# A transformer step on one core: projections, convolution and V weights taken in halves, more buffers for the first and last expert tiles

## The diff under test

- The Z tiles go in the order c_a half 0, c_b half 0, c_a half 1, c_b half 1, and then the others as before. Sigmoid and product are done for each half.
- The first 15 taps of half 0 are done on their own, each in two column pieces of 512; the next 16 alternate with the first 16 taps of half 1; the last 15 taps of half 1 are again alone and in pieces.
- The V weights are loaded and split in two halves of k instead of two halves of columns; both low parts are made by VectorE, and GpSimd's remaining constants wait for them. The transposes of the tap and state rows go behind the third tile. The conv state has its own semaphore.
- The layer norm's variance and the head norms begin one unit later; the layer norm's deviation lies in the other pool tile.
- In the experts, tile 1 has its own buffer for its turned rows, and its turning stands ahead of the first gate product. The last tile's down weights go into the (then free) gate weights' buffer, its result into other PSUM banks, and its scaling is shared by ScalarE and VectorE.

```diff
+Z_ORDER = (ZCA, ZCB, ZCA + 1, ZCB + 1, ZFQ, ZFQ + 1, ZFK, ZFK + 1, ZQ, ZQ + 1, ZK, ZK + 1, ZG, ZG + 1, ZPU, ZPU + 1)
...
-        lstd = m.Z[:, ZPU, :]
+        lstd = m.Z[:, ZPU + 1, :]
...
-        SIG_AT, TAIL_AT, MEAN_AT, VAR_AT, NORM_AT = 2 * PER, 2 * PER + 4, 36, 38, 37
+        SIG_AT = (filled(ZCB), filled(ZCB + 1))
+        TAIL_AT, MEAN_AT, VAR_AT, NORM_AT = SIG_AT[1] + 4, 36, 39, 38
...
-        splits = [(wv_hi[:, :, c], wv_lo[:, :, c], wv[:, :, c]) for c in (slice(0, W), slice(W, 2 * W))]
+        splits = [(wv_hi[:, c], wv_lo[:, c], wv[:, c]) for c in (slice(0, KC // 2), slice(KC // 2, KC))]
...
-                for c, src in ((0, GV), (W, FV)):
-                    e.dma_start(wv[:, :, c:c + W], w_rows[:, :, src:src + W]).then_inc(wv_in, 16)
+                for p in range(2):
+                    k = slice(p * KC // 2, (p + 1) * KC // 2)
+                    for c, src in ((0, GV), (W, FV)):
+                        e.dma_start(wv[:, k, c:c + W], w_rows[:, k, src:src + W]).then_inc(wv_half[p], 16)
...
+                e.wait_ge(w_lo, 2)
                 constants_rest(e, m, consts)
                 for i, (hi, lo, whole) in enumerate(splits):
-                    if i == 1:
+                    if i < 2:
                         continue
...
-                        e.activation(y, y, ACT.Sigmoid).then_inc(sig, 1)
+                        e.activation(y[:, c], y[:, c], ACT.Sigmoid).then_inc(sig, 1)
...
+                def tap_alone(k, c):
+                    tap(k, c, 0, SEQ // 2)
+                    tap(k, c, SEQ // 2, SEQ)
+                    e.drain()
+                gated(0)
+                for k in range(TAPS - 1, TAPS - 1 - ALONE, -1):
+                    tap_alone(k, 0)
+                gated(1)
+                for k in range(TAPS - 1 - ALONE, -1, -1):
+                    tap(k, 0)
+                    tap(k + ALONE, 1)
+                    e.drain()
+                for k in range(ALONE - 1, -1, -1):
+                    tap_alone(k, 1)
...
+                    if t == 2:
+                        turn_rows()
...
+                        if t == 0 and k % (KC // 2) == 0:
+                            e.wait_ge(w_lo, 2 * k // KC + 1)
...
+                def high_down_last(s, c):
+                    e.wait_ge(m.d_in[c], 16 * s + 16)
+                    e.wait_ge(gate_mm, 2 * s + 2)
+                    e.copy(wd_last[:, half_e(c)], m.wd[:, half_e(c)]).then_inc(down_hi, 1)
...
+                high_turned(1, hgT1_hi)
                 high_up(0)
+                high_gate(1)
                 act_silu(0, 0)
-                high_gate(1)
-                high_turned(1)
...
+                high_down_last(2 * n - 1, 1)
+                high_down_last(2 * n - 1, 0)
+                high_he(2 * n - 1, 1)
                 take_y(2 * n - 2, 0, n - 1)
-                high_he(2 * n - 1, 1)
-                high_down(2 * n - 1, 1)
-                high_down(2 * n - 1, 0)
-                take_y(2 * n - 1, 1, n - 1)
+                e.activation(yo[:, 1, 0:512], ps[:, 0, :], ACT.Copy, scale=gate_col[1][:, 0:1]).then_inc(y_half, 1)
...
                 turn(0, 0, 0)
+                turn(1, 1, 0)
                 gate_up(0, 0)
-                turn(1, 1, 0)
                 turn_he(0, 0)
-                gate_up(1, 1)
+                gate_up(1, 1, hgT1_hi, hgT1_lo)
...
-                down(2 * n - 1, 1)
+                e.wait_ge(he_lo, 2 * n)
+                for c in (1, 0):
+                    down_half(2 * n - 1, 1, c, wd_last, 0)
```

More of the change, by code:

```diff
@@ L53 @@
 Z_GROUPS = (GQ, GK, GG, FQ, FK, CA, CB, PU)
-Z_ORDER = (5, 6, 3, 4, 0, 1, 2, 7)
 ZQ, ZK, ZG, ZFQ, ZFK, ZCA, ZCB, ZPU = range(0, 16, 2)
+Z_ORDER = (ZCA, ZCB, ZCA + 1, ZCB + 1, ZFQ, ZFQ + 1, ZFK, ZFK + 1, ZQ, ZQ + 1, ZK, ZK + 1, ZG, ZG + 1, ZPU, ZPU + 1)
 FROW = 32
@@ L244, in projections @@
         std_ready, normed, turned, ht_ready, ht_read = sem("std_ready"), sem("normed"), sem("turned"), sem("ht_ready"), sem("ht_read")
-        x_in, wv_in, small_in = m.x_in, m.wv_in, m.small_in
+        x_in, wv_in, small_in, cst_in = m.x_in, m.wv_in, m.small_in, m.cst_in
         w_hi, w_lo = sem("w_hi"), sem("w_lo")
@@ L256, in projections @@
         consts, g1_in, tap_in = sem("consts"), sem("g1_in"), sem("tap_in")
+        wv_half = [wv_in, sem("wv_half")]
         w_rows = m.w_in[0].rearrange("(p k) n -> p k n", k=KC)
         NZ = len(Z_ORDER)
-        PER = 2 * NCH
-        ALL = NZ * PER + NCH
+        ALL = NZ * NCH + NCH
         cols = lambda n: slice(n * CH, (n + 1) * CH)
-        filled = lambda tile: (Z_ORDER.index(tile // 2) + 1) * PER
-        SIG_AT, TAIL_AT, MEAN_AT, VAR_AT, NORM_AT = 2 * PER, 2 * PER + 4, 36, 38, 37
+        filled = lambda tile: (Z_ORDER.index(tile) + 1) * NCH
+        SIG_AT = (filled(ZCB), filled(ZCB + 1))
+        TAIL_AT, MEAN_AT, VAR_AT, NORM_AT = SIG_AT[1] + 4, 36, 39, 38
         fox_norms = [(z, g, n) for z, g in ((ZFQ, m.fqg8[:]), (ZFQ + 1, m.fqg8[:]), (ZFK, m.fkg[:]), (ZFK + 1, m.fkg[:]))
@@ L269, in projections @@
         NN = len(fox_norms)
-        assert NORM_AT >= filled(ZFK) and NORM_AT + NN < ALL and VAR_AT + 1 < (NZ - 1) * PER
-        tapped = [(k, c) for k in reversed(range(TAPS)) for c in range(2)]
-        splits = [(wv_hi[:, :, c], wv_lo[:, :, c], wv[:, :, c]) for c in (slice(0, W), slice(W, 2 * W))]
+        PU_AT = filled(ZPU)
+        assert NORM_AT >= filled(ZFK + 1) and NORM_AT + NN < ALL and VAR_AT + 1 < PU_AT
+        ALONE = TAPS // 2
+        splits = [(wv_hi[:, c], wv_lo[:, c], wv[:, c]) for c in (slice(0, KC // 2), slice(KC // 2, KC))]
         splits += [(wsm_hi[:], wsm_lo[:], wsm[:])]
-        splits += [(wz_hi[:, f % 2], wz_lo[:, f % 3], wz[:, f % 3]) for f in range(2 * NZ)]
+        splits += [(wz_hi[:, f % 2], wz_lo[:, f % 3], wz[:, f % 3]) for f in range(NZ)]
         with nc.Block() as block:
@@ L292, in _ @@
                     e.dma_start(xt[t % 4][0:r, :], src).then_inc(x_in[t % 4], 16)
-                for f in range(2 * NZ):
-                    c = Z_GROUPS[Z_ORDER[f // 2]] + f % 2 * P
+                for f in range(NZ):
+                    c = Z_GROUPS[Z_ORDER[f] // 2] + Z_ORDER[f] % 2 * P
                     if f >= 3:
@@ L316, in _ @@
                 for g in range(2):
-                    e.dma_start(cst[:, g, :], m.state_conv[0, g * (DEC_B // 2):(g + 1) * (DEC_B // 2)].rearrange("b t c -> (b t) c")).then_inc(small_in, 16)
+                    e.dma_start(cst[:, g, :], m.state_conv[0, g * (DEC_B // 2):(g + 1) * (DEC_B // 2)].rearrange("b t c -> (b t) c")).then_inc(cst_in, 16)
                 e.memset(wsm[:], 0.0)
@@ L355, in _ @@
                     square(t)
-                e.wait_ge(wv_in, 32)
-                high(0)
-                high(1)
+                for p in range(2):
+                    e.wait_ge(wv_half[p], 32)
+                    high(p)
                 square(2)
@@ L363, in _ @@
                     if t == NT - 3:
-                        e.wait_ge(small_in, 64)
+                        e.wait_ge(small_in, 32)
                         high(2)
@@ L373, in _ @@
                     e.wait_ge(z_done, n + 1)
-                    if n < NZ * PER:
-                        z = 2 * Z_ORDER[n // PER] + n % PER // NCH
-                        if n == (NZ - 1) * PER:
+                    if n < NZ * NCH:
+                        z = Z_ORDER[n // NCH]
+                        if n == PU_AT:
                             e.wait_ge(l_scaled, NCH)
@@ L381, in _ @@
                         e.copy(m.ZS[:, cols(n % NCH)], ps_z[0:FROW + H, n % 4, 0:CH]).then_inc(z_out, 1)
-                    if n % NCH == NCH - 1 and n // NCH + 2 < 2 * NZ:
+                    if n % NCH == NCH - 1 and n // NCH + 2 < NZ:
                         high_z(n // NCH + 2)
-                    if n + 1 == SIG_AT:
+                    if n + 1 in SIG_AT:
+                        c = SIG_AT.index(n + 1)
                         e.drain()
-                        e.activation(y, y, ACT.Sigmoid).then_inc(sig, 1)
+                        e.activation(y[:, c], y[:, c], ACT.Sigmoid).then_inc(sig, 1)
                     if n == MEAN_AT:
@@ L436, in _ @@
                         norm(1)
-                        hi, lo, whole = splits[1]
-                        e.wait_ge(w_hi, 2)
-                        e.tensor_tensor(lo, whole, hi.bitcast(F32), ALU.subtract).then_inc(w_lo, 1)
+                        for p in range(2):
+                            hi, lo, whole = splits[p]
+                            e.wait_ge(w_hi, p + 1)
+                            e.tensor_tensor(lo, whole, hi.bitcast(F32), ALU.subtract).then_inc(w_lo, 1)
+                    if t == 2:
                         e.wait_ge(rows_mm, 1)
@@ L450, in _, with gated, tap @@
                 e.tensor_scalar(m.fqg8[:], m.fqg[:], HD ** -0.5, None, ALU.mult)
[L451 to L455, removed]
+                def gated(c):
+                    e.wait_ge(sig, c + 1)
+                    e.wait_ge(z_out, SIG_AT[c])
```

(97 more changed lines are left out.)

## What the kernel has to compute

```python
h = rms_norm(x, p['norm1_g'])
z = h @ p['w_in']
(g_q, g_k, g_v, g_g, g_a, f_q, f_k, f_v, f_f, c_a, c_b, p_u) = jnp.split(z, IN_SPLITS, axis=-1)
...
u = c_a * jax.nn.sigmoid(c_b)                        # 256 channels
u_ext = jnp.concatenate([conv_prefix, u], axis=1)
o_conv = silu(layer_norm(causal_dwconv(u_ext, conv_w, conv_b), ln_g, ln_b))   # 31 taps
...
x = x + mix @ p['w_out']
x = x + hier_moe(rms_norm(x, p['norm2_g']), ...)     # for each expert: (silu(h wg) * (h wu)) wd
```

## The kernel as it stood

| | |
|---|---|
| time, median of 3 | 1258.36 us |
| the profiled execution | 1259.35 us |
| its span in the trace | 1257.6 us |
| TensorE busy | 1091.0 us (87%) |
| VectorE busy | 816.5 us (65%) |
| ScalarE busy | 549.6 us (44%) |
| GpSimd busy | 284.8 us (23%) |
| mean granted TensorE clock | 0.916 |

### One profiled run, no edit

The page is one execution under the profiler, slowest core; times in us unless marked ns, Lnnn a source line. Parts: engine busy times, 40 slices in busy tenths (PEclk is TensorE's granted clock), DMA queues, the critical chain, the costliest instruction groups (busy, mean ns, idle before and its releaser), DMA issues. The chain is left out here.

```text
span 1257.6 us, 17721 instructions
## 1 busy us (share of the span) xinstructions
PE 1091.0 (87%) x6099; PEld 881.6 (70%) x6099; DVE 816.5 (65%) x1034; ACT 549.6 (44%) x671; POOL 284.8 (23%) x207
## 2 busy tenths in 40 slices
PE   1999999589549876988887999589999999999995
PEld 0879999479337454556565888367888888888883
DVE  3630499847686374565555343669889888988881
ACT  3221321033452332233434211147777777877772
POOL 5021221100340000000000000012455444544532
PEclk9999999799757678898998999768999999999997
DMA  6301111110111245555627212198989999866642
GB/s 195 77 1 34 51 51 34 34 54 1 30 36 22 68 122 160 159 156 159 181 66 294 110 67 84 52 374 329 387 304 314 402 389 389 314 206 187 195 105 34
DMA packets 96782, 195.85 MB, mean 156 GB/s; under 512 B 18507, under 2 KB 72112, under 8 KB 84412
## 3 DMA queue, kind: packets, MB, share of 16 engines
q1 hardware_dynamic: 88652, 165.96, 37.8%
q0 software_dynamic: 7776, 27.99, 8.6%
q10 hardware_dynamic: 288, 1.05, 0.2%
HBM read 209.12 MB, written 23.89 MB: 185 GB/s over the span
## 5 line engine op out<-in xcount | busy, mean ns | idle before, releaser
L2183 PE MATMUL ps<-low,hgT_hi 128*128 128x512 f32 x352 | 140.5, 399 | 0.0
L184 PE MATMUL ps<-hT_hi,wz_hi 128*128 128x352 f32 x384 | 127.7, 333 | 0.0
L184 PE MATMUL ps<-hT_lo,wz_hi 128*128 128x352 f32 x384 | 124.3, 324 | 0.0
L184 PE MATMUL ps<-hT_hi,wz_lo 128*128 128x352 f32 x384 | 124.1, 323 | 0.0
L2101 DVE TENSOR_TENSOR low<-wg,wg_hi 128x2048 fp32r<-128x2048 f32 x44 | 100.6, 2287 | 9.4 <-PE ps L2184 8.2
L2120 DVE TENSOR_TENSOR low<-wd,wd_hi 128x2048 fp32r<-128x2048 f32 x44 | 100.1, 2286 | 1.8 <-ACT wd_hi L2034 1.5
L1988 POOL DMA_INDIRECT out_y_rows<-yo,scol x22 | 54.8, 2490 | 202.0 <-ACT yo L2051 171.9
L2111 DVE TENSOR_TENSOR low<-wu,wu_hi 128x2048 fp32r<-128x2048 f32 x44 | 98.8, 2284 | 0.8 <-ACT wu_hi L2028 0.8
L379 ACT COPY Z<-ps 128x352 f32<-128x352 f32 x48 | 21.7, 453 | 169.7 <-PE ps L184 169.7
L463 DVE SCALAR_TENSOR_TENSOR Z<-Z,tapT 128x1023 f32<-128x1023 f32 (+29 forms) x60 | 90.0, 1540 | 2.3
L1560 POOL DMA_DIRECT2D normed_rows<-h x9 | 4.9, 543 | 369.0 <-DVE h L1623 369.0
(11 more groups left out here) (439 smaller groups left out, 2543.9 us busy)
## 6 DMA issues: line engine op xcount, KB each, us to landing
wg<-in_exp_w_gate SPq DMA_DIRECT2D x44, 1024.0 KB
wu<-in_exp_w_up SPq DMA_DIRECT2D x44, 1024.0 KB
wd<-in_exp_w_down SPq DMA_DIRECT2D x44, 1024.0 KB
kpg<-in_cache_k SPq DMA_DIRECT2D x128, 128.0 KB, 2.1
vpg<-in_cache_v SPq DMA_DIRECT2D x128, 128.0 KB, 2.5
wz<-in_w_in SPq DMA_DIRECT2D x16, 512.0 KB, 4.2
out_y_rows<-x SPq DMA_DIRECT2D x9, 512.0 KB, 2.6
x<-in_x_prompt SPq DMA_DIRECT2D x8, 512.0 KB, 11.9
```

The costliest lines, as they stand in the source:

```text
L184: i = e.matmul(out, a, b, start=(k == n == 0), stop=(k == len(pairs) - 1 and n == 2))
L2183: e.matmul(ps[:, 2 * b + n, :], hgT_hi[:, k, :], low(b, c)[:, k - c * KC // 2, :], start=False, stop=False)
```

## Timing with the edit

Faster: a run takes 2.9% less time than it did.

| | before | after |
|---|---|---|
| time, median of 4 | 1258.62 us | 1221.35 us (1218.77 to 1224.62) |
| ratio, 95% interval | | 0.9708, 0.9678 to 0.9737 |
| the profiled execution's span | 1257.6 us | 1216.8 us |

(Before has one run more here than above.) By the medians the change takes off 1258.62 - 1221.35 = 37.3 us; the two profiled executions are 40.8 us apart, since the one of after was its fastest. What follows places the 40.8.

A forecast was written before the change was run, and what follows sets the result against it. TensorE was taken to run almost without a break up to 326 us, so gains go straight down its queue. The terms, 14 + 13 - 2 + 5 + 2 = 32 us, gave 1226 us, range 1217 to 1236.

The forecast's parts named there:

- The V products: Projections: first V product at about 18 to 20 us instead of 33 us, a gain of 13 to 15 us.
- The convolution's end: Projections: the convolution ends earlier by more than TensorE's 14.3 us wait, or within 3 us of it; gain 12 to 14 us.
- the six projection units: Convolution: half 0 needs 6 units instead of 12, so its taps start about 23 us earlier relative to TensorE.
- the pieces: Convolution: a tap in two pieces adds 0.1 to 0.15 us to the mean of 1.54, 2 to 5 us for thirty.
- The later variance and head norms: Layer norm's variance and head norms, one unit later: a loss of 2 us.
- The first expert tiles: Experts: one of two waits for the turned rows (5.4 us together) goes, a gain of 2 us.
- The last tile: Experts: the 5.5 us wait before the last down product mostly goes and the clock is warmer; gain 5 us.
- The rival: Convolution: sixty pieces at a whole operation's 1.54 us each add 46 us, giving about 1263 us; slower given 0.03.

## Looking back

### Why the prediction was right

The main cause of the 37.3 us is that two waits were taken out of TensorE's in-order queue in the projections, which nothing behind them absorbed: the wait for GpSimd's half of the V weights' low part (12.7 us) and the wait for the end of the convolution (14.3 us). With GpSimd's half behind its constants again, and TensorE's first V product waiting for it, the changed kernel took 1235.59 us instead of 1221.35, and with the convolution alone as before 1235.86 us. The two together are 28.7 of the 37.3 us. The expert stage as before cost another 11.4 us (1232.70 us), and one detail of the change, the later variance and head norms, had cost 3.7 us by the trace. The parts add up: 14.2 + 14.5 + 11.4 for the three, less the 5.2 us that the detail costs by the medians, are 34.9 us, as near to 37.3 as runs that spread by 6 us let one see. By the spans they are 18.7 + 16.4 + 9.8 - 3.7 = 41.2 us, against 40.8; about 3.6 of the 18.7 us arose in the attention stage, whose instructions are the same, so this agreement is closer than the runs can vouch for.

The forecast was 1226 us, from five terms that summed to 32 us. Term by term, against the profiled executions (40.8 us apart):

- The V products were to start 13 to 15 us earlier; they started 16.3 us earlier (33.13 to 16.83). Right, and a little small: the V weights' first half arrived early enough for its high part to start at 11.8 us instead of 14.25. In the kernel before, GpSimd did its half only at 27 us, behind 15 us of constants. With that order restored and the first product waiting for both halves, it was at 32.01 again. The cut into halves of k was not undone alone. An estimate from the rows: the second half's low part was done at 19.02 us (14.40 + 4.62), so a first product that waited for both would have started about 2 us later than 16.83. Most of the gain is then the order on GpSimd.
- The convolution's end was to come ahead of TensorE, or within 3 us of it; gain 12 to 14 us. It did: the wait of 14.3 us is gone, with 0.5 us to spare (213.93 against 214.47). The start of the convolution moved by 142.04 - 102.14 = 39.9 us, of which 16.3 are the V start and 23.6 the six projection units that half 0 no longer waits for, forecast as 23. But the pieces, forecast to cost 2 to 5 us, cost more, and other terms were left out: from the first tap to the last it was 104.1 us (103.61 to 207.72) against 93.8, 10.3 us more. The whole tap had been priced at its mean of 1.54 us, which holds the stops beside GpSimd's subtractions; without a stop it takes 1.27 us (the median), and two pieces take 2 x 0.747 = 1.49, so thirty taps in pieces cost 6.7 us more. Half 1's product now lies between the taps and takes another 1.5 us (129.73 to 131.20; what goes ahead of the first tap is 1.2 us shorter for it), and the longer convolution met nine subtractions instead of eight, about 2 us. By the forecast's own figures, 23 less 2 to 5 less 14.3, the convolution would have had 4 to 7 us to spare; that 0.5 us was left and no wait came back was luck. No run has the new order without the pieces, so what the pieces by themselves gain or lose is not shown.
- What the terms for the convolution and the first expert tiles did not hold is the slow clock behind a wait. In the idle 14.3 us the granted clock fell to 0.50, the lower of its two levels, 1.2 GHz (a mean of 0.60 over the stretch), and the twelve matmuls behind it took 6.6 us; without the wait they take 3.7. With the old convolution put back, the trace showed it again: start 14.1 us later, end 16.4 us later. The Trainium skill, in "TensorE: Matmul & The Clock Gate", section "What's actually happening", says that an idle array drops to 1.2 GHz and that activity releases the throttle; the trace agrees in direction and in the factor (0.956 us for the slowest mean matmul, 0.459 for the fastest).
- The later variance and head norms were to cost 2 us; they cost 3.7. TensorE idled 4.3 us ahead of the next stage, since VectorE's last head norm came one unit later; with this alone undone the idle time was 0.8 us and the span 1213.1 instead of 1216.8 us.
- The first expert tiles were to bring 2 us, by one of two waits for the turned rows (5.4 us together). They brought 5.2 us. The waits there went from 5.4 to 3.3 us (2.45 and 0.85), which is the 2 us of the forecast; the other 3 us are mostly the slow clock. The second tile's gate and up products took 14.1 us behind the 3.0 us wait (851.76 to 865.84), with the granted clock at 0.55 in the first 7 us, and 11.3 us without it, at 1.00.
- The last tile was to bring 5 us and brought 5.2. Here the warmer clock had been counted: its product took 7.54 us behind a 5.5 us wait, with the granted clock at 0.75, and 5.7 us now, at 1.00.

So the mechanism of each term held. The sizes were off by about 2 to 4 us in four of the five terms, in three of them towards a larger gain, which is why the time came out at the low side of the forecast. The rival, that sixty pieces at the price of whole operations would make the kernel slower, was not borne out: a piece's median is 0.747 us against 1.269 for a whole tap.

### What to carry to other kernels

In a kernel whose busiest engine runs one queue from end to end, a wait in that queue costs its full length or more where nothing behind it absorbs it: waits of 14.8 and 14.4 us that were put back here cost 14.2 and 14.5 us by the medians, and 18.7 and 16.4 by the traces. Look on which engine's list the awaited work stands behind something that nobody needs yet: here 15 us of constants stood ahead of one 4.5 us subtraction. Price a TensorE wait as its length plus the slow matmuls behind it, which were 2 to 3 us more for waits of 3 to 15 us here. When work is started earlier on another engine, compute where it ends against the consumer's arrival, and price its operations by their median with the stops counted apart, not by a mean that holds the stops: here the two met with 0.5 us to spare, where the forecast had 4 to 7.

### What the runs showed of the hardware that was not expected

- The price of a wait on TensorE showed up at four places with waits of different lengths: behind 14.3 us, 6.6 instead of 3.7 us; behind 3.0 us, 14.1 instead of 11.3; behind 5.5 us, 7.5 instead of 5.7; behind 14.8 us ahead of the V products, the first dozen of matmuls at 0.63 instead of 0.39 us. In the first three the granted clock is lower behind the wait (means of 0.60, 0.55 and 0.75). For the last place the windows print 1.00, but that is no reading: the first entry of the clock in that trace lies at 37.6 us, just where the matmuls turn fast, and the lengths of the matmuls alone tell the rest.
- A tap on VectorE takes 0.75 us in a piece and 1.27 us whole, but up to 3.49 us when GpSimd's two-input subtraction runs: the piece that began at 111.3 us took 2.99 us, beside a subtraction of 2.41 us that began at 111.33. The nine taps that took 2.7 us or more are those that overlap with the nine subtractions, and no other took over 1.3 us. VectorE seems to stand still for nearly the whole of each subtraction (2.0 to 2.2 us more per tap). The Trainium skill, in "GPSIMD Engine Reference", section "1. Specifications", lists GpSimd's memory interfaces as shared with VectorE when VectorE's instruction has two inputs in SBUF; the trace agrees, with these numbers.
- The four runs of the changed kernel spread over 5.9 us (1218.77 to 1224.62), those of the kernel before over 2.7 (1257.96 to 1260.67), or 4.3 in the seven beside the experiments. One place is seen: the attention stage up to the output projection took 253.8 us in the changed kernel's profiled execution and 257.4 us in that with the V weights' half put back, with the same instructions. What varies there stays open.
